# Sample states stored through GpSimd's queue, behind the product that makes them

### What does this kernel compute?

```python
def hgrn2_branch(x, s0, w_in, lb, gnorm, w_out):
    q, f_logit, i_in, gate = jnp.split(x @ w_in, 4, axis=-1)
    q = jax.nn.silu(q).reshape(bsz, seq_len, N_HEADS_A, HEAD_K)
    log_f = jnp.logaddexp(jnp.log(lb), jnp.log1p(-lb) + jax.nn.log_sigmoid(f_logit))
    v = i_in.reshape(bsz, seq_len, N_HEADS_A, HEAD_V)
    o, s_new = hgrn2_recurrence(q, log_f, v, s0)
    # per chunk, with cum = cumsum(log_f):
    #   s_new = exp(cum_last) * s + k_end^T v
    #         = exp(cum_last) * (s + (kn * exp(-cum))^T v)
    o = o * lax.rsqrt(jnp.mean(jnp.square(o), axis=-1, keepdims=True) + LN_EPS)
    o = (o * gnorm).reshape(bsz, seq_len, E_A) * jax.nn.silu(gate)
    return o @ w_out, s_new

for layer in range(2):          # 0: hgrn2_branch, 1: chunk_gmlp_branch
    hp = layer_norm(ALPHA * hp + dp, ln_g[layer], ln_b[layer])
    hs = layer_norm(ALPHA * hs + ds, ln_g[layer], ln_b[layer])
```

### What was edited?

`store_state` goes from SyncE's program to GpSimd's. There it is issued for each half: in a head step, the first half behind the four products of the prompt's states and ahead of the second half's decay, the second half behind `state_out` and ahead of that step's part of `woa`; in the last step, both halves behind the decays. The wait for the decay product stays, now on GpSimd itself. The pieces are written with rows of 512 elements, the same 512 KB per half.

```diff
+            def store_state(p, h, hf):
+                si = si_of(p, h)
+                g.wait_ge(S["gXm"], 2 * si + hf + 1)
+                g.dma_start(out=cut(sso[h, :, hf * 1024:(hf + 1) * 1024], 512), in_=cut(S0[hf], 512)).then_inc(S["d_sso", hf], 16)
...
                 tprod(gi, 6, 8, 8 * gi + 7)
                 if is_sample(p, k - 2):
+                    store_state(p, k - 2, 0)
                     sdecayed(si_of(p, k - 2), 1)
...
                 state_out(gi)
+                if is_sample(p, k - 2):
+                    store_state(p, k - 2, 1)
                 if p == 1 and k == 1:
                     g.wait_ge(S["pob"], 2 * NT[0])
                 load_part(woa, (k - 1) // 2, 64 * ((k - 1) % 2))
...
                     sdecayed(si_of(p, H - 2), 0)
                     sdecayed(si_of(p, H - 2), 1)
+                    store_state(p, H - 2, 0)
+                    store_state(p, H - 2, 1)
...
                     sdecayed(si_of(p, H - 1), 0)
                     sdecayed(si_of(p, H - 1), 1)
+                    store_state(p, H - 1, 0)
+                    store_state(p, H - 1, 1)
...
-            def store_state(p, h):
-                si = si_of(p, h)
-                for hf in range(2):
-                    s.wait_ge(S["gXm"], 2 * si + hf + 1)
-                    s.dma_start(out=sso[h, :, hf * 1024:(hf + 1) * 1024], in_=S0[hf]).then_inc(S["d_sso", hf], 16)
...
-                    if is_sample(p, k - 2):
-                        store_state(p, k - 2)
...
                     turn_rows(p, n)
-                    if n == 3 and is_sample(p, H - 1):
-                        store_state(p, H - 1)
```

### Where does the old version spend its time?

The page is one execution under the profiler, slowest core; times in us unless marked ns, Lnnn a source line. Parts: engine busy times, 40 slices in busy tenths (PEclk is TensorE's granted clock), DMA queues, the critical chain, the costliest instruction groups (busy, mean ns, idle before and its releaser), DMA issues.

```text
span 1236.0 us, 25041 instructions; the slowest of 8 cores (1226.5 to 1236.0 us)
## 1 busy us (share of the span) xinstructions
PE 1197.2 (97%) x8880; PEld 656.7 (53%) x8880; DVE 844.0 (68%) x1474; ACT 733.7 (59%) x1404; POOL 636.5 (51%) x757
## 2 busy tenths in 40 slices
PE   5999999999898999999999999999999999999997
PEld 2666666566343445444466666566644444554443
DVE  4588887777594278636577777877769515875487
ACT  3788888788323367531368888888842435763300
POOL 5377667567412555662036667657650254567500
PEclk9999999999998999999999999999999999999999
DMA  8486678877848930499347777798675694008512
GB/s 213 83 161 134 144 162 173 155 137 162 187 129 103 163 67 2 71 148 185 108 112 153 135 163 127 154 182 181 152 164 143 116 162 76 1 1 135 105 68 77
DMA packets 103783, 157.38 MB, mean 127 GB/s; under 512 B 66544, under 2 KB 68592, under 8 KB 103664
## 3 DMA queue, kind: packets, MB, share of 16 engines
q0 software_dynamic: 22896, 78.80, 40.1%
q1 hardware_dynamic: 80768, 76.98, 23.5%
HBM read 192.73 MB, written 27.00 MB: 178 GB/s over the span
## 4 chain that ended last, share of the span: by engine, by line
PE 85%; DMA 5%; DVE 4%; ACT 2%; issue 2%; POOL 2%; SPq 0%; POOLq 0%; DVEq 0%; ACTq 0%
PE PS L305 85%; DMA ARENA<-ARENA 1%; DMA XT<-ARENA 1%; DMA ARENA<-xp 1%; DMA WBIG<-woa 1%; POOL ARENA L1473 1%; DVE ARENA L1147 1%; DVE ARENA L1157 1%; DVE ARENA L1144 1%; ACT L685 1%; ACT ARENA L761 0%; DVE ARENA L1032 0%; POOL ARENA L1414 0%; DVE ARENA L1160 0%; DVE ARENA L1115 0%
## 5 line engine op out<-in xcount | busy, mean ns | idle before, releaser
L305 PE MATMUL PS<-XT,WH 128*128 128x512 bf16 x2560 | 590.4, 381 | 6.1 <-ACT ARENA L815 3.4
L305 PEld LDWEIGHTS PS<-XT,WH 128*128 128x128 bf16 x2560 | 243.4, 98 | 277.0 <-issue 13.9
L305 PE MATMUL PS<-WBIG,OT 128*128 128x512 bf16 x1024 | 228.3, 381 | 4.9 <-DMA WBIG<-woa 2.7
L305 PEld LDWEIGHTS PS<-WBIG,OT 128*128 128x128 bf16 x1024 | 99.1, 98 | 123.7 <-issue 9.3
L685 ACT ACT_TABLE_LOAD x108 | 138.6, 1283 | 3.0 <-PEq L141 1.1
L1167 DVE SCALAR_TENSOR_TENSOR ARENA<-ARENA,PS 128x512 f32<-128x512 f32 (+1 forms) x80 | 46.6, 591 | 136.0 <-ACT ARENA L816 136.0
L305 PE MATMUL PS<-WH,XT 128*128 128x128 bf16 x2048 | 129.5, 219 | 0.0
L1429 POOL TENSOR_TENSOR ARENA<-ARENA 128x4 f32<-128x4 f32 x64 | 43.3, 676 | 154.3 <-DVE ARENA L1032 154.3
L305 PEld LDWEIGHTS PS<-WH,XT 128*128 128x128 bf16 x2048 | 119.6, 98 | 4.1
L1473 POOL TENSOR_TENSOR ARENA<-ARENA,GB 128x512 bf16<-128x512 f32 (+1 forms) x68 | 86.7, 1302 | 65.9 <-DVE ARENA L1194 65.9
L305 PE MATMUL PS<-WBIG,XT 128*128 128x512 bf16 x512 | 112.8, 379 | 0.0
(11 more groups left out here) (162 smaller groups left out, 1879.5 us busy)
## 6 DMA issues: line engine op xcount, KB each, us to landing
WH<-wia POOLq DMA_DIRECT2D x64, 512.0 KB, 8.7
ARENA<-s SPq DMA_DIRECT2D x32, 512.0 KB, 5.3
sso<-ARENA SPq DMA_DIRECT2D x32, 512.0 KB, 7.6
WH<-wuz POOLq DMA_DIRECT2D x32, 512.0 KB, 9.0
ARENA<-xp SPq DMA_DIRECT2D x24, 512.0 KB, 6.2
WBIG<-woa POOLq DMA_DIRECT2D x32, 256.0 KB, 5.6
WBIG<-wv POOLq DMA_DIRECT2D x16, 512.0 KB, 11.6
WBIG<-wob POOLq DMA_DIRECT2D x16, 512.0 KB, 8.0
```

The lines of the kernel that those rows point to most:

```text
L305: return pe.matmul(out, lhsT=lhsT, rhs=rhs, start=start, stop=stop, skip_group_check=True)
```

### How long did it take before?

| what | before |
|---|---|
| time, median of 3 runs | 1241.32 us (1239.72 to 1242.11) |
| the profiled execution's own time, its span on the slowest core | 1237.02 us, 1236.0 us |
| spans of the 8 cores | 1226.5 to 1236.0 us |
| TensorE busy | 1197.2 us, 97% |
| GpSimd busy | 636.5 us, 51% |
| software queue (GpSimd's) | 78.80 MB, 40.1% of the 16 DMA engines' span |
| hardware queue (SyncE's) | 76.98 MB, 23.5% |
| stores of the states on SyncE's queue | 32 of 512 KB, median 7.6 us from issue to landing, at most 11.8 us |
| a head step's store and the next key transposition | issued from 730.40 us, and at 740.02 us |

### Faster or slower?

Change in run time: -0.35%.

The changed kernel takes 1236.2 us in the median against 1240.03 us for the kernel before, run beside it: a ratio of 0.9965, 95% interval 0.9952 to 0.9977, so 3 to 6 us less, 4.3 us by the ratio.

What follows compares the result with a forecast made beforehand. TensorE, busy for 97% of the span, was taken to bound the kernel, so only its few waits mattered. The terms -2 - 1 + 1.5 = -1.5 us took 1241.3 to 1239.8 us, range 1234.5 to 1245.0.

Steps and rivals of the forecast that it cites:

- three terms: Key transpositions -2 us, ScalarE's first gates behind row transpositions -1 us, last output weights of pass 0's heads +1.5 us.
- about 2 us of the 3.8 us back: TensorE's 3.8 us waits for key transpositions: without stores on SyncE's queue, possibly still landing, about 2 us come back.
- Row transpositions, 1 us back: End of pass 0: store off SyncE's queue returns about 2 of 3.4 us behind first gates, counted half, 1 us.
- The 24.01 us of the four: Last step of pass 0: queue time of four row transpositions behind the store at 360.14 us, said to delay ScalarE's cast.
- Issues on GpSimd, some 18 us in all: Two added issues per sample head, about 0.56 us each, on a half-idle engine; off the path except ending pass 0's heads.
- Output weights, 1.5 us more wait: End of pass 0's heads: two 512 KB stores ahead in GpSimd's queue, issue 1.1 us later, 1.5 us more wait.
- the strongest case made for 1247 us: Megabyte ahead of output weights drains first, some 6 us more wait, nothing won at transpositions; slower was given chance 0.20.

### Why was the prediction right in its direction and where its steps failed?

The main cause of the measured gain is not the queue that the stores use but the moment at which the parameter loads behind them start. SyncE's program used to wait for GpSimd's decay product before it stored, and the 512 KB of a norm's gain or bias, which come later in that program, waited with it and then ran into the next transpositions and weight loads. With the stores moved but this wait kept, the gain was gone (ratio to before 1.000, 0.9985 to 1.0016); with the stores left in place and the parameter loads put ahead of the wait, most or all of it was there (0.9978, 0.9960 to 0.9995, where the change itself has 0.9965, 0.9952 to 0.9977). The measured 1236.2 us lies in the forecast range of 1234.5 to 1245.0 us, but not by the forecast's mechanism: of its three terms one had the right size for a reason that was half right, one brought nothing, and one had the wrong sign. That the direction came out is in part luck.

- **Key transpositions, "about 2 us of the 3.8 us back".** The forecast took TensorE's waits for them on core 3 and gave half to the stores that share SyncE's queue. Right in size: the wait fell from 2.51 to 0.54 us in the mean of the cores. The reason given, a store that may still be landing, was half of it. At the place named, the transposition at 740.02 us behind the store of 730.40 us, core 3 waited 0.56 us and the other cores not at all: 0.07 us in the mean over 640 to 795 us. The other two waits of the 3.8 us, 1.43 and 1.79 us, came behind a parameter load. In the mean of the cores the wait sat at the two steps of pass 1 in which store and parameter load both came late, and taking away either one was enough: 1.79 us in pass 1 before, 0.27 us with only the stores gone from the queue, 0.12 us with only the loads earlier. The Trainium skill, DMA: Bandwidth & Descriptors, section "Queues, rings and completion order", has each DMA engine take turns between the queues that have work, a packet from each. By that a transposition waits less for a megabyte in another queue than for one in its own; the 0.27 us agree.
- **Row transpositions, 1 us back.** At the end of pass 0 a store stood ahead of four transpositions of normed rows on SyncE's queue, and the forecast was that without it ScalarE's first gates would come earlier. This step failed. The 24.01 us of the four are the stretch from the first issue to the end of the last, pauses included, and not time held by the store. In the same trace the store had landed by about 365 us, the transposition right behind it took 2.8 us, and the late one, 16.1 us, was issued at 369.85 us, 0.3 us ahead of layer 1's weights `wv`. The changed kernel has no store there and its mean wait is 1.05 us in place of 0.65 us, with landings of 14.1 to 15.5 us on four cores in place of 14.3 and 16.1 us on two; with the store put back alone, none of the four cores that were compared waited there, nor did they without it. A row read as "behind" was read as "because of". All eleven landings of 13.9 us and more were of transpositions issued 0.3 us ahead of `wv`, but six others at that distance landed in 6.8 to 9.3 us; what holds them on some cores was not isolated.
- **Issues on GpSimd, some 18 us in all, free but for the end of pass 0's heads.** Right: GpSimd is busy 12.5 us longer (649.0 against 636.5 us, on the slowest core of each) and TensorE does not wait longer for it (0.76 us before, 0.54 us after in the mean, for the cast of the states in pass 1).
- **Output weights, 1.5 us more wait.** The forecast was that two stores of 512 KB ahead of the last output weights in GpSimd's queue, and an issue 1.1 us later, would make TensorE wait longer. This is the step that failed by the most, in sign: in the mean of the cores 1.55 us became 0.45 us, and with the clock behind it 2.41 us became 0.66 us, so -1.75 us where +1.5 us was forecast. With the stores moved and SyncE's wait kept, the wait was 2.25 us, and 3.31 us with the clock, 0.9 us more than before. The later issue accounts for it (14.4 us behind the step's key transpositions in place of 12.7 us); the stores ahead did not make the weights land later (9.0 us from issue to landing, 9.8 us before), so nothing is seen of a megabyte that drains first, the strongest case made for 1247 us. What the forecast missed is that the same change lets SyncE issue LNG, the 512 KB of a norm's gain, at 293.06 us in place of 303.68 us (core 3), out of the way of those weights. That is worth 3.31 - 0.66 = 2.65 us, more than the cost.
- **The clock was in no term.** The wait for output weights is followed by a stretch at the lower of TensorE's two clock levels: in the kernel before, a wait of 3.9 us on core 5 and then a granted clock of 0.79 and 0.87 over twice 10 us (310 to 330 us), 3.4 us lost. The Trainium skill, TensorE: Matmul & The Clock Gate, section "HAM oscillation — how this bites in real kernels", describes a wait for a DMA after which the engine starts again at the lower clock; the windows of core 5 agree.
- **The sum.** -1.5 us was forecast, -4.3 us (-6.0 to -2.9) measured. With -1.75 us in place of +1.5 us at the output weights and nothing in place of -1 us at the row transpositions it would have been -3.75 us, inside that interval. That the terms, read from one execution, add up so well says little beyond their order.

The Trainium skill, DMA: Bandwidth & Descriptors, says in section "Issuing engines are not separate DMA queues" that issuing from another engine only saves the issuing sequencer's time. As a rule against moving the stores at all it would have forecast no change. The time of the kernel that moved them with SyncE's wait kept agrees (1.000), though its wait for key transpositions in pass 1 fell from 1.79 to 0.27 us. What the move freed was a program's order.

### What carries over to other kernels?

An engine that issues DMAs is an in-order program: a wait in it holds everything that stands behind, also transfers that need nothing of it. When such a wait is removed or moved, list what stood behind it, see when each of these now starts and what it ran into before; that can be worth more than the transfer that was moved, and reordering two statements may bring the same. And sum waits over all cores before a wait of the slowest one is priced.

### What was not expected of the hardware?

- The wait of one core is no measure for a kernel: for the same output weights it was 0 to 3.9 us on the eight cores before, and for a row transposition the longest landing was 6.8 to 16.1 us.
- In the whole-chip profiles nine waits of TensorE for the output weights, of 2.2 to 3.9 us, were each followed by 1.7 to 3.4 us lost to the clock between 310 and 330 us, and the shorter ones by none. A wait of 3.9 us so cost 7.3 us on core 5 before. It does not hold for every wait: one of 2.6 us for a key transposition (core 5 with the loads first, at 66.81 us) was followed by a granted clock of 1.00.
- Two 512 KB stores in the same queue ahead of two 256 KB loads did not lengthen the landing of those loads: with the parameter load out of the way it was 6.7 us behind them and 8.4 us with the stores on the other queue (means of the 8 cores).
